# A decoder layer on one core: the first half's queries in two passes of 260 tokens

## The edit

The query stage runs over the 16 weight blocks twice, once for each tile of 260 tokens, so every block is loaded and split twice. It has three slots for the weights and four for the results. The first tile's queries are copied on the chip as well, its scores come between the passes' products, and its selection runs on VectorE beside the second pass; the planner begins with `finish` (gates and indices) of that tile and then its gathers. The storage of the selection moves to a fixed place at the top of the on-chip memory.

```diff
+        env["select"] = Select(nc, sems, top, consts, env["keys"], env["qt"], env["keys_loaded"], env["q_loaded"])
...
-                    beside.select.on_sync(sp, io, ("query", 0, 1))
...
-                if not part.ns:
-                    pe.wait_ge(keys_loaded, 16)
...
+    SLOTS, QRING = 3, 4
+    TURNS = (2, 5, COUNT, COUNT + 3, COUNT + 6)
+    SCORES = (NH + 1, NH + 2, COUNT + 1, COUNT + 2)
...
                 def load(n):
-                    if n >= 2:
-                        sp.wait_ge(w_low, n - 1)
-                    sp.dma_start(raw[:, n % 2], io["peer_wq"][n]).then_inc(w_loaded[n % 2], 16)
+                    if n == SLOTS - 1:
+                        sp.wait_ge(o.o_summed, KD)
+                    if n >= SLOTS:
+                        sp.wait_ge(w_low, n - SLOTS + 1)
+                    sp.dma_start(raws[n % SLOTS], io["peer_wq"][n % COUNT]).then_inc(w_loaded[n % SLOTS], 16)
...
+                def store_queries(n):
+                    at = n // COUNT * QT
+                    sp.wait_ge(q_taken, n + 1)
+                    sp.dma_start(io["query_saved"][n % COUNT, :, at:at + QT], out[:, n % QRING]).then_inc(q_stored[n % QRING], 16)
...
-                for n in range(2, COUNT):
+                for n in range(SLOTS, 2 * COUNT):
                     load(n)
-                    if n in (4, 5, 6, 7, 8):
-                        store_rows(n - 4)
-                    sp.wait_ge(q_taken, n - 1)
-                    sp.dma_start(io["query_saved"][n - 2, :, 0:TS], out[:, n % 2]).then_inc(q_stored[n % 2], 16)
-                    if n == NH + 3:
-                        for s in range(2):
-                            sp.wait_ge(q_stored[s], 16 * (NH // 2))
-                        sp.dma_start(qt[:], io["query_saved"][0:NH, :, 0:P].rearrange("j p n -> p j n")).then_inc(q_loaded, 16)
-                for n in range(COUNT - 2, COUNT):
-                    sp.wait_ge(q_taken, n + 1)
-                    sp.dma_start(io["query_saved"][n, :, 0:TS], out[:, n % 2]).then_inc(q_stored[n % 2], 16)
+                    store_queries(n - SLOTS)
+                    if n - SLOTS in TURNS:
+                        store_rows(TURNS.index(n - SLOTS))
+                for n in range(2 * COUNT - SLOTS, 2 * COUNT):
+                    store_queries(n)
...
-                def query(n, t):
-                    tok = part.tiles[t]
-                    if n < 2:
-                        pe.wait_ge(s_low, 1 if t == 0 else 2)
-                    else:
-                        pe.wait_ge(q_taken, n - 1)
+                def query(n):
+                    t = n // COUNT
+                    if n % COUNT == 0:
+                        pe.wait_ge(s_low, t + 1)
+                    if n >= QRING:
+                        pe.wait_ge(q_taken, n - QRING + 1)
                     pe.wait_ge(w_low, n + 1)
                     for k in range(KD):
                         for q, (w, v) in enumerate(((wh, sh), (wh, sl), (wl, sh))):
-                            mm = nc.tensor.matmul(o.ps[n % 2][:, t, 0:QT], w[:, n % 2, k], v[:, k, tok],
+                            mm = nc.tensor.matmul(o.ps[n % 2][:, n // 2 % 2, 0:QT], w[n % SLOTS][:, k], v[:, k, part.tiles[t]],
                                                   start=k == 0 and q == 0, stop=k == KD - 1 and q == 2)
-                    if t == 1:
-                        mm.then_inc(q_summed, 1)
+                    mm.then_inc(q_summed, 1)
...
-                query(0, 0)
-                query(1, 0)
-                query(0, 1)
-                query(1, 1)
-                for n in range(2, COUNT):
-                    for t in range(2):
-                        query(n, t)
-                    if n <= SAMPLES + 2:
-                        turn(n - 2)
+                for n in range(2 * COUNT):
+                    query(n)
+                    if n in TURNS:
+                        turn(TURNS.index(n))
+                    if n in SCORES:
+                        quart = SCORES.index(n)
+                        if quart == 0:
+                            pe.wait_ge(keys_loaded, 16)
+                        pe.wait_ge(q_direct, NH * (quart // 2 + 1))
+                        select.on_tensor(pe, ("scores", 0, quart))
...
                 def high(n):
-                    act.wait_ge(w_loaded[n % 2], 16 * (n // 2 + 1))
-                    if n >= 2:
-                        act.wait_ge(q_summed, n - 1)
-                    S.activation(wh[:, n % 2], raw[:, n % 2], ACT.Copy).then_inc(w_high, 1)
+                    act.wait_ge(w_loaded[n % SLOTS], 16 * (n // SLOTS + 1))
+                    if n == SLOTS - 1:
+                        act.wait_ge(o.o_low, KD)
+                    if n >= SLOTS:
+                        act.wait_ge(q_summed, n - SLOTS + 1)
+                    S.activation(wh[n % SLOTS][:], raws[n % SLOTS], ACT.Copy).then_inc(w_high, 1)
...
+                split(0)
...
-                for n in range(COUNT):
-                    if n + 2 < COUNT:
-                        high(n + 2)
-                    act.wait_ge(q_summed, n + 1)
-                    if n >= 2:
-                        act.wait_ge(q_stored[n % 2], 16 * (n // 2))
-                    S.activation(out[:, n % 2].rearrange("p (t n) -> p t n", t=2), o.ps[n % 2][:, :, 0:QT], ACT.Copy).then_inc(q_taken, 1)
-                    if 2 <= n <= SAMPLES + 2:
-                        turned_rows(n - 2)
+                split(1)
+                high(2)
+                for n in range(2 * COUNT):
+                    if n + SLOTS < 2 * COUNT:
+                        high(n + SLOTS)
+                    else:
+                        act.wait_ge(q_summed, n + 1)
+                    if n >= QRING:
+                        act.wait_ge(q_stored[n % QRING], 16 * (n // QRING))
+                    S.activation(out[:, n % QRING], o.ps[n % 2][:, n // 2 % 2, 0:QT], ACT.Copy).then_inc(q_taken, 1)
+                    if n < COUNT:
+                        act.wait_ge(q_taken, n + 1)
+                        dst = select.qt if n < NH else select.second_half
+                        S.activation(dst[:, n % NH], out[:, n % QRING, 0:P], ACT.Copy).then_inc(q_direct, 1)
+                    if n in TURNS:
+                        turned_rows(TURNS.index(n))
+                    if n in SCORES:
+                        select.on_scalar(act, ("scores", 0, SCORES.index(n)))
...
             def _(pool):
                 for n in range(KD):
                     o.split_low(pool, nc.gpsimd, n)
-                for n in range(COUNT):
+                for n in range(2 * COUNT):
                     pool.wait_ge(w_high, n + 1)
-                    nc.gpsimd.tensor_tensor(wl[:, n % 2], raw[:, n % 2], wh[:, n % 2].bitcast(F32), ALU.subtract)\
+                    if n >= SLOTS:
+                        pool.wait_ge(q_summed, n - SLOTS + 1)
+                    nc.gpsimd.tensor_tensor(wl[n % SLOTS][:], raws[n % SLOTS], wh[n % SLOTS][:].bitcast(F32), ALU.subtract)\
                         .then_inc(w_low, 1)
...
+                rest(1)
+                for step in range(STEPS):
+                    select.on_vector(dve, ("select", 0, step))
...
+    for _ in range(STEPS):
+        feed.take(-20.0, [])
+    feed.main.remove(("finish", 0))
+    feed.main.insert(0, ("finish", 0))
+    first = [("rows", 0), ("rows", 1)]
     for cut, gap, room in cuts():
...
+        self.second_half = self.s2[:, 0:NH]
...
-            if m:
-                sp.wait_ge(self.scored, 4 * m + 2 * half)
+            sp.wait_ge(self.scored, 4 * m + 2 * half)
...
-            pe.wait_ge(self.q_loaded, 16 * (2 * m + quart // 2 + 1))
+            if m:
+                pe.wait_ge(self.q_loaded, 16 * (2 * (m - 1) + quart // 2 + 1))
             self.room(pe, e)
-            qt = self.qt if m or quart < 2 else self.first_half
+            qt = self.qt if m or quart < 2 else self.second_half
```

More of the change, by code:

```diff
@@ L118, in kernel_program @@
     with ExitStack() as top:
+        ceiling = [SBUF_TOP]
         def sb(stack, name, shape, dt=F32):
-            return stack.enter_context(nc.sbuf_tensor(name, shape, dt))
+            t = stack.enter_context(nc.sbuf_tensor(name, shape, dt))
+            assert nc.sbuf_base <= ceiling[0], f"{name} reaches {nc.sbuf_base}"
+            return t
         def pb(stack, name, shape, dt=F32):
@@ L196, in kernel_program @@
         with ExitStack() as rest:
+            ceiling[0] = SELECT_AT
             sparse = env["sparse"] = Sparse(nc, io, sb, sems, rest, consts)
             env["feed"] = Feed(BESIDE_INTERVAL)
-            env["select"] = Select(nc, sb, pb, sems, rest, consts, sparse, env["keys"], env["qt"], env["keys_loaded"], env["q_loaded"])
+            env["select"].go_on(sparse, pb(rest, "score_ps", [P, QJ, NKEY]))
             beats = plan_beside(env["feed"])
@@ L231, in kernel_program @@
             peer_down(**env)
+SBUF_TOP = 229376
 W_IN_AT = 217056
@@ L2109, in store_x, with output_and_queries @@
```

(116 more changed lines are left out.)

## What the kernel has to compute

```python
D_MODEL = 1024; SEQ = 1024; N_KEYS = 128; PEER_HEADS = 8; PEER_DKEY = 256; PEER_HALF = 128; PEER_TOPK = 16

def _layer(x, c, shift_prev, wkv0, k_buf, v_buf, lp):
    ...
    mix, shift_new, wkv_new, k_new, v_new = _mixer(x * (1.0 + sc_m) + sh_m, shift_prev, wkv0, k_buf, v_buf, lp)
    x = _layernorm(DEEPNORM_ALPHA * x + gt_m * mix, lp['ln1_g'], lp['ln1_b'])
    ff = _peer(x * (1.0 + sc_f) + sh_f, lp)
    x = _layernorm(DEEPNORM_ALPHA * x + gt_f * ff, lp['ln2_g'], lp['ln2_b'])

    def one_block(xb):                                   # in _peer, 128 tokens
        q = (xb @ lp['peer_wq']).astype(jnp.float32).reshape(PEER_BLOCK, PEER_HEADS, 2, PEER_HALF)
        s1 = jnp.einsum('bhd,kd->bhk', q[:, :, 0], lp['peer_sub_keys'][0].astype(jnp.float32))
        s2 = jnp.einsum('bhd,kd->bhk', q[:, :, 1], lp['peer_sub_keys'][1].astype(jnp.float32))
        v1, i1 = lax.top_k(s1, PEER_TOPK)
        v2, i2 = lax.top_k(s2, PEER_TOPK)
        cand = (v1[..., :, None] + v2[..., None, :]).reshape(PEER_BLOCK, PEER_HEADS, PEER_TOPK * PEER_TOPK)
        sc, ci = lax.top_k(cand, PEER_TOPK)
        ...
        gate = jax.nn.softmax(sc, axis=-1).reshape(PEER_BLOCK, PEER_HEADS * PEER_TOPK)
        u = lp['peer_u'][idx]
        act = jax.nn.gelu(jnp.einsum('bkd,bd->bk', u, xb).astype(jnp.float32), approximate=False)
        return jnp.einsum('bk,bkd->bd', (gate * act).astype(xb.dtype), lp['peer_v'][idx])
```

## Where the time went without the edit

| | us |
|---|---|
| time, median of 3 runs (3984.72 to 4007.78) | 3999.0 |
| the profiled execution: its own time 3984.72, span | 3984.4 |
| busy: TensorE (PE) / VectorE (DVE) / ScalarE (ACT) / GpSimd (POOL) | 3415.2 / 2435.9 / 1206.3 / 1559.1 |
| query blocks `wq_raw`, issue to landing: shortest / median / longest | 3.5 / 4.2 / 6.2 |
| in the query stage TensorE waits for the low split `wq_low` | 6.4 in all |
| first tile's scores on TensorE, from / to | 978.6 / 998.7 |
| first gather of an expert row / first dot | 1177.2 / 1182.3 |
| one dot, median | 1.22 |

### Its profile

One profiled execution on the slowest core, in us unless ns is written; L12 is line 12 of the kernel. 1 busy time (PEld: TensorE's weight loads), 2 busy tenths in 40 slices (PEclk: granted clock), 3 DMA queues, 4 the chain that ended last, 5 costly groups with the idle time before them and its releaser, 6 DMA issues.

```text
span 3984.4 us, 60373 instructions
## 1 busy us (share of the span) xinstructions
PE 3415.2 (86%) x23179; PEld 2613.5 (66%) x23179; DVE 2435.9 (61%) x4890; ACT 1206.3 (30%) x2124; POOL 1559.1 (39%) x1308
## 2 busy tenths in 40 slices
PE   5989977887986666777999999999979999989997
PEld 3888836777665664455677777777756666666665
DVE  4743342230787776775587887878747676664345
ACT  3422212232431112213223523535532222222222
POOL 0221100023236662453454554454525555554530
PEclk8999985888998996788999999999989999999998
DMA  5211151324247564757999999999999999999992
GB/s 210 69 60 50 47 219 53 130 78 139 74 120 256 175 193 152 266 197 279 322 342 331 358 356 323 377 326 373 333 344 379 393 395 376 384 391 387 387 346 80
DMA packets 383630, 1002.92 MB, mean 252 GB/s; under 512 B 37129, under 2 KB 135377, under 8 KB 375664
## 3 DMA queue, kind: packets, MB, share of 16 engines
q0 software_dynamic: 150912, 549.52, 37.6%
q1 hardware_dynamic: 232432, 449.49, 31.8%
HBM read 892.33 MB, written 106.55 MB: 251 GB/s over the span
## 4 chain that ended last, share of the span: by engine, by line
PE 36%; DMA 8%; DVE 5%; ACT 2%; issue 1%; SPq 1%; POOL 0%; DVEq 0%; ACTq 0%
PE hid_ps L3377 19%; PE kept_ps L3707 7%; DMA v_raw<-in_v 6%; PE ff_ps L2582 5%; PE score_ps L3707 3%; PE gates_ps L3387 2%; DVE u_rows L2525 1%; ACT first L3421 1%; DVE dl L3774 1%; DVE first L3449 1%; DMA hidden_back<-hidden_saved 1%; DMA qt<-query_saved 1%; DMA v_rows<-in_v,idx_v 1%; DVE w_low L3780 0%; DVE acc L3787 0%
## 5 line engine op out<-in xcount | busy, mean ns | idle before, releaser
L2487 POOL DMA_INDIRECT u_rows<-in_u_rows,idx_u x512 | 657.8, 1285 | 852.3 <-DVE dots L2525 773.5
L2498 POOL DMA_INDIRECT v_rows<-in_v,idx_v x512 | 567.4, 1108 | 416.4 <-PE ff_ps L2582 204.1
L2525 DVE CUSTOM_DVE_ANT_0 u_rows<-u_rows,x_rows 128x1024 f32<-128x1024 f32 x384 | 475.9, 1252 | 29.9 <-DVE acc L3787 10.2
L3377 PE MATMUL hid_ps<-dh,u_high 128*128 128x512 f32 x1152 | 464.2, 403 | 5.2 <-DVE u_low L3460 5.2
L3377 PE MATMUL hid_ps<-dl,u_high 128*128 128x512 f32 x1152 | 462.8, 402 | 0.0
L3377 PE MATMUL hid_ps<-dh,u_low 128*128 128x512 f32 x1152 | 461.5, 401 | 0.0
L3652 ACT ACTIVATE dh<-v_raw 128x1024 fp32r<-128x1024 f32 x128 | 135.8, 1061 | 597.1 <-DMA v_raw<-in_v 384.4
L3707 PE MATMUL kept_ps<-w_high,dh 128*128 128x512 f32 x768 | 313.9, 409 | 0.0
L3707 PE MATMUL kept_ps<-w_high,dl 128*128 128x512 f32 x768 | 306.7, 399 | 0.0
L3707 PE MATMUL kept_ps<-w_low,dh 128*128 128x512 f32 x768 | 305.1, 397 | 0.0
L3460 DVE TENSOR_TENSOR u_low<-u_raw,u_high 128x1024 fp32r<-128x1024 f32 x144 | 176.4, 1225 | 160.0 <-ACT u_high L3402 154.8
(11 more groups left out here) (611 smaller groups left out, 7507.4 us busy)
## 6 DMA issues: line engine op xcount, KB each, us to landing
u_raw<-in_u SPq DMA_DIRECT2D x128, 512.0 KB, 6.6
v_raw<-in_v SPq DMA_DIRECT2D x128, 512.0 KB, 8.4
hidden_saved<-hid SPq DMA_DIRECT2D x128, 256.0 KB, 6.2
gates_saved<-gates SPq DMA_DIRECT2D x32, 1024.0 KB, 7.3
hidden_back<-hidden_saved SPq DMA_DIRECT2D x128, 256.0 KB, 10.3
g_back<-gates_saved SPq DMA_DIRECT2D x64, 320.0 KB, 12.0
slab_late<-in_w_ada SPq DMA_DIRECT2D x16, 1024.0 KB, 7.4
g_back<-gates_saved SPq DMA_DIRECT2D x32, 384.0 KB, 16.3
```

Source lines behind the costliest of these rows:

```text
L2487: self.nc.gpsimd.indirect_dma_start(self.u[:, n % RU], None, self.io["u_rows"], bass.IndirectOffsetOnAxis(ap=index, axis=axis)).then_inc(l ...
L2498: self.nc.gpsimd.indirect_dma_start(self.v[:, n % RV], None, self.io["v"], bass.IndirectOffsetOnAxis(ap=index, axis=0)).then_inc(self.v_la ...
L2525: V.tensor_tensor_reduce(self.u[:, n % RU], self.u[:, n % RU], self.rows(i), 1.0, 0.0, ALU.mult, ALU.add, accum_out=self.dots[:, i % 2, k: ...
L3377: mm = nc.tensor.matmul(ps[b % 2][:], u[:, b % RING, k], h[:, k], start=at == 0, stop=at == 3 * KD - 1)
```

## Measured

The edit cost 1.4% of the run time.

The changed kernel takes 4052.0 us (median of 4 runs, 4046.2 to 4061.6) beside 4001.2 us of the kernel before (4 runs, 3984.7 to 4007.8): ratio 1.0142, 95% interval 1.0119 to 1.0164. It is slower by some 1.4% by that ratio; the two medians alone lie 50.8 us, 1.3%, apart. The profiled execution took 4046.2 us, with a span of 4044.2 us.

What follows compares the result with a forecast made beforehand. The prediction took the query stage to be bound by one weight load at a time, over 32 passes. Sum: 3999 + 57 - 12 - 15 = 4029, predicted 4030 us, range 3980 to 4075 us.

Steps and rivals of the forecast that it cites:

- A pass of about 5.5 us: Query stage: a pass of 24 products takes about 5.5 us, since the third slot brings no second load in flight.
- The query stage grows by 57 us: Query stage: 28 chained loads of 5.5 us, with start and end about 170 us against some 113 before: +57 us.
- 12 us given back at the start of the second half: Start of the second half: its inputs no longer wait for the first tile's scores, about 12 us less.
- 15 us from earlier gathers: Later stages: gathers begin near the second pass's end, 43 dots of 1.22 us move beside the second half: 15 us less.

## Afterwards

### Why the prediction was right, and which of its terms were not

**The cause.** The kernel became slower (4052.0 us against 4001.2, ratio 1.0142) because the query stage loads one block of weights at a time, and the change gave it twice as many blocks. SyncE's order is load, store, load, and the store waits for an eviction; ScalarE's order is split, evict, and the split waits for the block just loaded. In the changed kernel one pass shows it: split at 918.86 us, eviction 919.83, store 920.22, load 920.59, next split 924.32, 5.46 us for 24 products that take some 3 us. With only SyncE's stores put one block further back, so that two loads are under way, the evictions came 3.20 us apart instead of 5.42 and the kernel took 3988.9 us, ratio 0.9991 to the kernel before (0.9977 to 1.0005). With this ring of waits loosened at ScalarE instead, evicting ahead of the split, it took 3997.3 us, ratio 1.0011 (0.9996 to 1.0027). The doubled splits and bytes were in both.

The Trainium skill says, in "DMA: Bandwidth & Descriptors", section "Anatomy of one DMA — SWDGE (gpsimd) path", that DMA engines do not wait on semaphores and that any such wait happens on the sequencer that issues the transfer. That section describes transfers issued by GpSimd; the trace agrees for SyncE's: the load of 920.59 us is issued 0.37 us behind the store of 920.22, which itself comes only when the eviction of 919.83 (0.37 us long) is over.

**A pass of about 5.5 us, one load at a time, despite the third slot.** Right: of the 28 turns that wait for a load, 23 took 5.48 us on average.

**The query stage grows by 57 us.** Too small: the last eviction came 71.8 us later. From its first product to the end of its last eviction the stage took 112.9 us before (860.1 to 973.0), as long as forecast, and 183.0 us after (861.6 to 1044.6), where 154 for 28 chained loads and 16 for start and end were forecast. The 28 turns, from the eviction of 876.13 us to that of 1038.43, took 162.3: five of them were 6.3 to 8.8 us long, as SyncE stored a block of rows between store and load, which the forecast left out. Start and end took 20.7 us, of which 14.5 passed before the first eviction: the fourth block's load was issued at 868.95 us, behind the second store of x, and the first eviction waited for that block's split.

**12 us given back at the start of the second half.** The forecast was that the second half's first products need no longer wait for the first tile's scores. This step failed. That wait did vanish, but the planner, one tile ahead, put the second tile's scores in the same place, and their queries come back from memory in two loads. The waits of TensorE after, from 1040 to 2000 us, show it:

```profile
PE score_ps L3136 <- DMA qt<-query_saved: 23.4, 3, 17.7
...
PE ps_b L681 <- POOL w_low_b L605: 12.1, 8, 4.2
```

The first input product came 32.3 us after the last eviction, 26.4 us before the change. With the selection put back beside the second half, so that no tile's scores stand there, it was 13.8 us: the price of 12 us was right (26.4 - 13.8 = 12.6), and the change did not collect it. The inputs themselves, for which the forecast had no term, took 8.0 us longer (284.3 against 276.3). GpSimd had 63 gathers among its low splits there and 31 before, and TensorE waited 12.1 us for those splits instead of 4.4:

```profile
L2524 POOL DMA_INDIRECT u_rows<-in_u_rows,idx_u x63 | 85.8, 1362 | 60.9 <-DVE dots L2562 48.3 <-issue 11.6
L605 POOL TENSOR_TENSOR w_low_b<-w_b,w_high_b 128x1024 fp32r<-128x1024 f32 x33 | 82.9, 2518 | 58.7 <-ACT w_high_b L600 58.4
```

With the selection late, and 31 gathers there again, that wait was 3.6 us but the stretch still 281.4, so the wait goes with the gathers, while what makes up most of the 8.0 us stays open.

**15 us from earlier gathers.** The direction held and the size was short: 25.9 us between the last product of `peer_up` and the end. `peer_up` itself gained nothing (1139.5 us against 1138.8). The four measured kernels that begin their gathers early need 1000 to 1005 us for this stretch, the two that begin late 1021 (the changed kernel with its selection put back) and 1026 (the kernel before), so 20.9 of the 25.9 us go with the early start. Half of the gain lies behind the main loop: with late gathers the sparse tiles' closing products still ran when the main loop ended, with early ones they were some 62 us ahead of it. The rows are of the kernel before and of the changed one:

```profile
L2582 PE MATMUL ff_ps<-v_rows,diag x2048: 589/592/1061, 1839.3 to 3851.4; 128*16 128x512 f32 x187
...
L3741 PE MATMUL ff_ps<-v_rows,consts x48: 171/379/483, 3902.0 to 3939.5; 128*128 128x256 f32 x32, 128*128 128x8 f32 x16
```

```profile
L2619 PE MATMUL ff_ps<-v_rows,diag x2048: 589/592/605, 1923.5 to 3856.7; 128*16 128x512 f32 x187
...
L3792 PE MATMUL ff_ps<-v_rows,consts x48: 171/379/483, 3906.4 to 3947.9; 128*128 128x256 f32 x32, 128*128 128x8 f32 x16
```

The stream of expert rows ends at nearly the same moment in both, although everything around it came 85 us later: it ended 80 us earlier by the work around it, more than the 52 us of dots (43 of 1.22 us) that the forecast moved, and TensorE's own products, which go on to 4010 us, kept most of that.

**The sum.** Forecast +57 - 12 - 15 = +30 us, 4030 us in a range of 3980 to 4075. In the two profiles it is +71.8 up to the last eviction, +5.9 and +8.0 at the second half's start and inputs, 0.0 from there to the last product of `peer_up`, and -25.9 at the end: +59.8 us of span; the medians lie 50.8 us apart. The sign and the cause were right, while the loss was larger than forecast in its first term and the give-back at the second half's start did not come. The time stayed inside the range in part because the larger gain at the end (10.9 us more than forecast) offset some of these misses.

**What a mended ring leaves.** With two loads under way the changed kernel is level with the kernel before and not faster. Its last eviction comes at 974.8 us (972.4 before), but its second half starts 20.2 us later: the selection, 52 us of VectorE steps by the plan's prices, hid behind passes of 5.5 us and not behind passes of 3 us. It ended at 988.1 us, and the second half's first loads were issued at 991.4; with the eviction put ahead of the split they were 1005.4 and 1008.6, the loads again 3.2 us behind the selection. The stretch behind `peer_up` is shorter by 21.1 us, which about makes up for it.

**What stays open.** The selection beside the second pass is worth about nothing here: put back to its old place, with the two passes kept, the ratio was 1.0126 (1.0100 to 1.0153) against 1.0142 (1.0119 to 1.0164). Whether moving the second tile's scores behind the first inputs would make it pay wasn't settled: that run took 4040.6 us, ratio 1.0113 (1.0081 to 1.0144), and TensorE then waited 25.9 us for VectorE to finish the first tile's indices.

### What to carry to other kernels

Before a stream of weights is doubled, follow one turn of its ring through the orders of all engines: a slot more brings no second load in flight if a store between two loads waits, through another engine's order, for the load just issued. A loop that is hidden behind products of 5.7 us shows only once the products per load are halved; that it exists can be read from the profile before, in an engine that waits for the landing in nearly every turn (ScalarE, ahead of 13 of its 16 high splits). And when work is moved ahead, look at what the planner puts in its place: here the second tile's scores took the wait of the first.

### What the runs showed of the hardware

In the changed kernel one load of 0.5 MB at a time landed in 3.8 us (median; 4.2 in the kernel before, also one at a time), and with the stores one block further back, two under way, in 4.2 us, while the traffic in the stretch of 862 to 974 us rose from 128 to 202 GB/s. In this stage the time of a landing thus hardly followed the byte rate, and a second load under way cost the median at most 0.4 us. TensorE's granted clock in the same stretch was 0.95 before, 0.85 in the changed kernel, which left it idle for 38 of 112 us, and 0.94 with two loads under way.
